# A streaming encoder step on eight cores: float32 products for the 72-column layers, and the own tokens scanned as nine blocks of eight

## The chip, the cores and the metric

One Trainium2 chip, all 8 cores, one program on each. The metric is the device time of the slowest core in microseconds. A core has TensorE (PE; its weight loads are listed as PEld), VectorE (DVE), ScalarE (ACT), GpSimd (POOL) and the DMA queue of SyncE (SP). The cores exchange nothing during the run.

## What is computed

One inference step of a one-layer encoder, for a prompt of 512 tokens and a sample of 64 tokens that share the weights (model width 1024, all data float32). After an RMS norm, one input projection gives an SSM input u, queries, keys, values and two gates. Then:

```python
# S5 mixer: 64 groups x 64 complex states, u in groups of 16 channels
s_t = abar * s_(t-1) + bbar @ u_t          # complex, per group
y   = re(c @ s_t) + d * u_t;  y = gelu(y);  y = y * sigmoid(y @ w_glu)
# sliding-window attention (16 heads, 4 kv heads, own chunk of 64 + 128 keys, sinks)
mixed = sigmoid(g_s) * (y @ p_ssm) + sigmoid(g_a) * (att @ p_att)
x = x + rmsnorm(mixed @ w_out)
x = x + rmsnorm(cross_attention(rmsnorm(x), 256 memory tokens) @ w_xo)
x = x + rmsnorm(square(relu(rmsnorm(x) @ w_ff1)) @ w_ff2)   # 1024 -> 4096 -> 1024
```

The outputs are the new x, the last keys and values, the last SSM states and the memory keys and values.

## The kernel before

**Tokens.** A core owns 72 tokens: 64 of the prompt (CH) and 8 of the sample (SOWN); OWN is 72. Each core has its own 72 columns go through all layers, and repeats for itself what it needs of the others: u of 384 earlier prompt tokens and of all sample tokens, and keys and values of its window. Input tiles are OWN_T (the own 72), E0_T, MIX_T, E1_T and E2_T (128 tokens each); each is normed on VectorE (`norm_sum`, `norm_scale` at L790, `norm_low` at L808) and multiplied by the eight U slabs at L1218, in that order.

**Slabs.** All weights come from HBM as 164 slabs of 128x1024 float32 (512 KB), in one fixed order (ORDER, L51): U, V, K, Q, GS and GA (gates), PATT, GLU, PSSM, OUT, MK, XQ, MV, XO, FF1 (32), FF2 (32). SP loads them into a ring of 12 buffers, which grows to 34 as other data die (MORE). A slab may be loaded when the one before it in its buffer has been used (`slab_done`). Ahead of some slabs SP waits for other things, such as `y_ps` after PSSM 2 and `mixl_ready` before XQ, and issues other transfers.

**Products of 16-bit halves.** A float32 weight w is used in two 16-bit halves. The high half is read in place as bfloat16 (`high`, the upper two bytes). The low half w - high is written as float16 over the lower two bytes, by VectorE (`lows`, L780) or GpSimd (`lows`, L400), as ON_POOL says. The activations are split too: the high part by ScalarE, the low part by VectorE (oH/oL, attH/attL, yH/yL, ygH/ygL, mixH/mixL, xH/xL, xaH/xaL, fH/fL). `tile` (L1164) then makes for each of eight 128x128 weight tiles three passes (high*high, high*low, low*high), or four where the last argument is True (PATT, GLU, PSSM, OUT, XO, FF2), all at L1173, into one of three PSUM banks that ScalarE or VectorE empties.

**The own scan.** VectorE makes bbar and the input norms, and then steps the 64 own tokens one after another: `step` (L886) is six small instructions on 32 pairs of groups in two independent halves (products at L889, sums at L895). Fifty steps stand ahead of the scores, with the norm and low half of the last input tile after steps 2 and 6 and the slab low halves of V, K and Q after every other step from 26 on; the last thirteen stand one in each round of the next stage. GpSimd first builds the powers of abar (L422 to L432), then steps the 8 sample tokens (L442 to L444), then makes low halves.

**Rounds.** The states brought in from earlier tokens are made by powers of abar and u: 16 rounds over pairs of groups, each with transposed powers (L1343), products (L1357), a gate slab on TensorE in twelve of them, and on VectorE the product with bbar (L952) and a sum (L942). Attention probabilities are then turned and multiplied (L1371 to L1396), the last two gate slabs and four PATT slabs follow, and then the SSM output (L1420, L1422), which needs the own states, `ch_ready` and `inject_ready`.

**Sub-layers.** After OUT, XO and FF2 comes `sub_layer`: squares, sums over features on TensorE (`total`, L1449), root, reciprocal, residual, and the next norm, whose result is split into xH and xL (L1113).

## Time and profile before

| | us |
|---|---|
| median of 3 runs | 524.43 (523.78 to 525.74) |
| span of the profiled execution (slowest core, core 2) | 519.3 |
| spans of the eight cores | 511.5 to 519.3 |
| mean granted TensorE clock of core 2 | 0.858 |

The profile's times run from the first to the last instruction of the slowest core. What the device takes beyond that span is in the median and not in the profile: 5.1 us here. A busy TensorE is not TensorE at its peak, because each matmul is shown with its whole pipeline length. "PEclk" is the granted clock as a share of 2.4 GHz: 1.00 is 2.4 GHz, 0.50 is 1.2 GHz. A float32 matmul leaves two matmul records and two weight-load records.

### The profile page before, as it was taken

To read this page: it belongs to the slowest core of one execution; us is meant where nothing else is said; L and a number is where in the kernel's file an instruction comes from. 1 tells how busy PE (TensorE), PEld (TensorE's weight loads), DVE (VectorE), ACT (ScalarE), POOL (GpSimd) and SP (SyncE) were. 2 spreads that over 40 slices of the span, in tenths; PEclk is the share of its full clock that TensorE was granted. 3 is DMA by queue.
4 is the path that set the end of the run, shared out by engine and by line. 5 is a ranking of instruction groups with operands and counts; after the bars stand their busy time and mean duration, and the time that the engine had idled before them with its cause. 6 is when DMAs were issued, how large, how long until landed. Compare 5 with 4: busy or idle time off the path is not lost.

```text
span 519.3 us, 12912 instructions; the slowest of 8 cores (511.5 to 519.3 us)
## 1 busy us (share of the span) xinstructions
PE 371.4 (72%) x5462; PEld 292.2 (56%) x5462; DVE 417.0 (80%) x873; ACT 133.4 (26%) x354; POOL 297.6 (57%) x194
## 2 busy tenths in 40 slices
PE   0676959381971688399999657599998736774995
PEld 0333544130661566276899657589546726764995
DVE  4786298999999949999865789969690788999982
ACT  4135841210010255133302303212302233341000
POOL 3499999955167301924432453756696634534990
PEclk9989879877795869788699887889998958799898
DMA  7970100066182527230266999996999999999100
GB/s 190 318 249 2 41 1 0 0 194 208 42 254 112 160 69 210 92 124 1 79 210 232 289 326 339 337 308 241 274 309 347 258 329 333 325 319 351 68 5 24
DMA packets 28601, 98.28 MB, mean 189 GB/s; under 512 B 4480, under 2 KB 5376, under 8 KB 28032
## 3 DMA queue, kind: packets, MB, share of 16 engines
q1 hardware_dynamic: 28544, 97.47, 58.2%
q8 instruction: 43, 0.70, 0.5%
q14 instruction: 14, 0.11, 0.1%
HBM read 94.20 MB, written 3.25 MB: 188 GB/s over the span
## 4 chain that ended last, share of the span: by engine, by line
DVE 48%; PE 36%; issue 7%; ACT 4%; DMA 3%; SPq 1%; DVEq 0%; ACTq 0%
PE ps L1173 19%; DVE own_s L895 12%; DVE raw L780 9%; DVE pp_own L889 6%; DVE x_stage L790 5%; PE ps L1493 4%; DMA raw<-in_slabs 3%; PE ps L1420 2%; DVE mb L952 2%; DVE fL L1141 2%; DVE r_b L942 2%; PE ps L1506 2%; DVE mem_x L790 2%; PE ps L1263 1%; DVE rroot L788 1%
## 5 line engine op out<-in xcount | busy, mean ns | idle before, releaser
L400 POOL TENSOR_TENSOR raw<-raw 128x1024 f16<-128x1024 f32 x76 | 204.2, 2699 | 163.2 <-DMA raw<-in_slabs 163.2
L780 DVE TENSOR_TENSOR raw<-raw 128x1024 f16<-128x1024 f32 x88 | 125.7, 1484 | 2.1 <-DMA raw<-in_slabs 2.1
L1218 PE MATMUL ps<-raw,hH 128*128 128x512 f16 (+3 forms) x160 | 56.0, 417 | 20.4 <-DVE hL L808 20.3
L895 DVE TENSOR_TENSOR own_s<-own_s,pp_own 128x32 f32<-128x32 f32 x252 | 69.6, 331 | 0.0
L1173 PE MATMUL ps<-xH,raw 128*128 128x72 f16 x640 | 36.1, 207 | 14.0 <-issue 9.1
L1173 PEld LDWEIGHTS ps<-xH,raw 128*128 128x128 bf16 (+1 forms) x640 | 35.5, 106 | 11.1 <-issue 6.0
L1218 PEld LDWEIGHTS ps<-raw,hH 128*128 128x128 f16 (+1 forms) x160 | 17.1, 107 | 43.9 <-DVE hL L808 21.5
L1173 PE MATMUL ps<-fH,raw 128*128 128x72 bf16 x512 | 35.8, 203 | 4.8 <-DVE raw L780 2.9
L1173 PE MATMUL ps<-xL,raw 128*128 128x72 f16 x320 | 35.8, 207 | 2.7 <-issue 2.7
L1173 PEld LDWEIGHTS ps<-fH,raw 128*128 128x128 bf16 (+1 forms) x512 | 35.4, 102 | 3.3 <-issue 3.3
L889 DVE TENSOR_TENSOR pp_own<-a_step,own_s 128x64 f32<-128x64 f32 x126 | 35.6, 324 | 1.7 <-ACT own_s L481 1.7
L1173 PEld LDWEIGHTS ps<-xL,raw 128*128 128x128 bf16 x320 | 33.2, 106 | 6.3 <-issue 6.2
L1173 PEld LDWEIGHTS ps<-fL,raw 128*128 128x128 bf16 (+1 forms) x512 | 35.4, 103 | 1.9 <-issue 1.9
L1173 PE MATMUL ps<-oH,raw 128*128 128x72 f16 x384 | 25.6, 213 | 15.0 <-DVE raw L780 15.0
L1173 PE MATMUL ps<-fL,raw 128*128 128x72 f16 x512 | 35.8, 203 | 0.0
L1218 PE MATMUL ps<-raw,hL 128*128 128x512 bf16 (+1 forms) x80 | 33.3, 416 | 0.0
L1173 PEld LDWEIGHTS ps<-oH,raw 128*128 128x128 bf16 (+1 forms) x384 | 23.4, 109 | 16.8 <-issue 15.8
L790 DVE SCALAR_TENSOR_TENSOR x_stage<-x_stage,vecs,rroot 128x128 f32<-128x128 f32 (+1 forms) x40 | 28.3, 776 | 0.2
L1357 PE MATMUL ps<-u_tok,turned 128*64 128x80 f32 x256 | 18.2, 270 | 12.2 <-DVE mb L952 9.2
L1173 PE MATMUL ps<-mmH,raw 128*128 128x256 f16 x128 | 23.9, 291 | 3.8 <-DVE raw L780 3.8
L1173 PE MATMUL ps<-oL,raw 128*128 128x72 f16 x192 | 24.3, 213 | 0.0
L1357 PEld LDWEIGHTS ps<-u_tok,turned 128*64 128x64 f32 x256 | 12.8, 156 | 19.0 <-issue 13.9
(282 smaller groups left out, 957.4 us busy)
## 6 DMA issues: line engine op xcount, KB each, us to landing
raw<-in_slabs SPq DMA_DIRECT2D x164, 512.0 KB, 11.7
x_stage<-in_x_tiles SPq DMA_DIRECT2D x4, 512.0 KB, 6.8
mem_x<-in_mem_tiles SPq DMA_DIRECT2D x2, 512.0 KB, 4.7
smk<-in_mem_k SPq DMA_DIRECT2D x1, 1024.0 KB, 14.1
smv<-in_mem_v SPq DMA_DIRECT2D x1, 1024.0 KB, 16.3
out_mem_k_new<-mkT SPq DMA_DIRECT2D x1, 1024.0 KB, 4.5
out_mem_v_new<-mv SPq DMA_DIRECT2D x1, 1024.0 KB, 8.2
bias<-in_bias SPq DMA_DIRECT2D x1, 864.0 KB, 4.4
```

Of the source, the lines that this page charges most:

```text
L400: g.tensor_tensor(low(t), raw[SLOT[t]][:], high(t), ALU.subtract).then_inc(low_pool, 1)
L780: v.tensor_tensor(low(t), raw[SLOT[t]][:], high(t), ALU.subtract).then_inc(low_dve, 1)
L790: last = v.scalar_tensor_tensor(x[:, k, 0:c], x[:, k, 0:c], vecs[:, gain, k:k + 1], rroot[:, 0:c], ALU.mult, ALU.mult)
L889: chain.mark(v.tensor_tensor(pp_own[:, :, :, r], a_step[:, :, :, r], own_s[:, t - 1, :, r].unsqueeze(1).broadcast_to([P, 2, 2, PAIRS // 2] ...
L895: chain.mark(v.tensor_tensor(own_s[:, t, :, r], own_s[:, t, :, r], by, ALU.add))
L942: last = v.tensor_reduce(r_b[:, c, 2 * o2_:2 * o2_ + 2].rearrange("p j c i -> p j (c i)"), mb[o2_ % 2][c][:], AX.X, ALU.add)
L952: last = v.tensor_tensor(mb[o2_ % 2][c][:], sums, b2, ALU.mult)
L1141: v.tensor_tensor(fL[:, j], f[j % 2][:], fH[:, j], ALU.subtract).then_inc(fl_ready, 1)
L1173: last = mm(out, w[:, c], x[:, k0 + k], start=(start and k == 0 and p == 0), stop=(stop and k == KT - 1 and p == len(parts) - 1))
L1218: last = mm(out[:, half], x[:, k], w[:, c], start=(k == 0 and p == 0), stop=(k == KT - 1 and p == 2))
L1357: last = mm(ps[64 * gi:64 * gi + 64, 6 + r // 2 % 2, o_:o_ + SLOTS * 16], turned[r % 3][:, c, 64 * gi:64 * gi + 64], u_tok[:, :, ch], star ...
L1493: last = mm(ps[:, 2 * m + half, :], x[:, k, m * P:(m + 1) * P], w[:, c], start=(k == 0 and p == 0), stop=(k == KT - 1 and p == 2))
```

## The change

- The slabs of U, V, K, MK and MV keep their 16-bit halves. For all others, 136 of 164, the weights are used as float32 straight from the buffer, `tile` makes one float32 product for each weight tile, and TensorE waits for the slab's transfer. No low half is made for them, and their activations are not split: h_own, q, y, yg, mix, xh, xa and f are used in float32.
- Of the low halves that stay, VectorE makes V, K, and the even ones of U, MK and MV; GpSimd makes the odd ones of U, MK and MV.
- The own and sample tokens are scanned together, as nine blocks of eight tokens (blocks 0 to 7 are the prompt's, block 8 the sample's). `local(j)` does step j in all nine blocks at once (products of 1152 elements, two sums of 576). Then the state at the end of each block is carried to the next with power 8 (`carried(b, b + 1, 7)`, seven times, 64 elements), and in the first seven rounds what each block lacks at step j is added in blocks 1 to 7 (448 elements). GpSimd no longer steps the sample tokens; it copies the eight powers into a_sub.
- The low halves of V and K are made ahead of the scan. The last input tile's norm stands after step 1, its low half after step 2.
- The own input tile goes into h_own and stays there, so two other buffers serve the other four tiles and SP waits for a low half only from the fourth tile on.
- GpSimd's clearing of ch_wide (it now shares its place with the scan's scratch) waits for the last `carried`.

```diff
-ON_POOL = [name in ("GS", "GA") or name == "PATT" and j not in (4, 6) or
-           name not in ("V", "K", "PATT") and (t % 3 == 1 if t >= SLAB["XQ", 0] else t % 2 == 1) for t, (name, j) in enumerate(SLAB_LIST)]
-LOW_COUNT = [sum(ON_POOL[i] == ON_POOL[t] for i in range(t + 1)) for t in range(NSLAB)]
+SPLIT = [name in ("U", "V", "K", "MK", "MV") for name, _ in SLAB_LIST]
+ON_POOL = [SPLIT[t] and name in ("U", "MK", "MV") and j % 2 == 1 for t, (name, j) in enumerate(SLAB_LIST)]
+LOW_COUNT = [sum(SPLIT[i] and ON_POOL[i] == ON_POOL[t] for i in range(t + 1)) for t in range(NSLAB)]
...
-STEPS_FIRST = 51
+SUB = 8
+BLOCKS = OWN // SUB
...
             def tokens(n):
-                if n >= 2:
+                if n >= 3:
                     sp.wait_ge(h_low, n - 1)
                 src = a["x_own"] if n == OWN_T else a["x_tiles"][n - 1]
-                sp.dma_start(x_stage[n % 2][:, :, 0:COLS[n]], src).then_inc(x_loaded[n], 16)
+                sp.dma_start(stage(n)[:, :, 0:COLS[n]], src).then_inc(x_loaded[n], 16)
...
             pool.wait_ge(bu_cp, 2 * KT)
-            for t in range(CH + 1, OWN):
-                seq(g.tensor_tensor(pp_smp[:], a_step[:], own_s[:, t - 1].unsqueeze(1).broadcast_to([P, 2, 2, PAIRS]), ALU.mult))
-                seq(g.tensor_tensor(own_s[:, t], own_s[:, t], pp_smp[:, 0], ALU.add))
-                last = g.tensor_tensor(own_s[:, t], own_s[:, t], pp_smp[:, 1, ::-1, :], ALU.add)
-                if t < OWN - 1:
-                    seq(last)
-                else:
-                    last.then_inc(smp_done, 1)
+            for part, c in ((0, 0), (1, 1)):
+                g.tensor_copy(a_sub[:, :, part], powers[:, c, :, 1:SUB + 1].rearrange("p r t -> p t r"))
+            g.tensor_scalar(a_sub[:, :, 2], powers[:, 1, :, 1:SUB + 1].rearrange("p r t -> p t r"), -1.0, None,
+                            ALU.mult).then_inc(sub_powers, 1)
             while todo[0] < SLAB["GA", 5]:
...
+            pool.wait_ge(fixed, 1)
             g.memset(ch_wide[:], 0.0).then_inc(tabs_clear, 1)
...
-            halves = [(Chain(dve, s_), slice(r0, r0 + PAIRS // 2)) for s_, r0 in ((low_pairs_seq, 0), (high_pairs_seq, PAIRS // 2))]
+            lows(SLAB["GS", 0])
+            by_block = own_s[:].rearrange("p (b j) c r -> p b j (c r)", j=SUB)
+            swapped = pp[:, 1].rearrange("p b (c r) -> p b c r", c=2)[:, :, ::-1]
             dve.wait_ge(bu_cp, 2 * KT)
 
-            def step(t):
-                for chain, r in halves:
-                    chain.after()
-                    chain.mark(v.tensor_tensor(pp_own[:, :, :, r], a_step[:, :, :, r],
-                                               own_s[:, t - 1, :, r].unsqueeze(1).broadcast_to([P, 2, 2, PAIRS // 2]), ALU.mult))
-                for part in range(2):
-                    for chain, r in halves:
-                        by = pp_own[:, 0, :, r] if part == 0 else pp_own[:, 1, ::-1, r]
-                        chain.after()
-                        chain.mark(v.tensor_tensor(own_s[:, t, :, r], own_s[:, t, :, r], by, ALU.add))
-
-            for t in range(1, STEPS_FIRST):
-                step(t)
-                if t == 2:
-                    norm_scale(4)
-                if t == 6:
-                    norm_low(4)
-                if t > 24 and t % 2 == 0:
-                    lows(SLAB["GS", 0], 1)
-            lows(SLAB["GS", 0])
+            def local(j):
+
+                wide = [P, 2, BLOCKS, 2 * PAIRS]
+                seq(v.tensor_tensor(pp[:], a_step[:].rearrange("p i c r -> p i (c r)").unsqueeze(2).broadcast_to(wide),
+                                    by_block[:, :, j - 1].unsqueeze(1).broadcast_to(wide), ALU.mult))
+                seq(v.tensor_tensor(by_block[:, :, j], by_block[:, :, j], pp[:, 0], ALU.add))
+                to = by_block[:, :, j].rearrange("p b (c r) -> p b c r", c=2)
+                return v.tensor_tensor(to, to, swapped, ALU.add)
+
+            def carried(b0, b1, j):
+
+                n = b1 - b0
+                came = by_block[:, b0 - 1:b1 - 1, SUB - 1]
+                v.tensor_tensor(pp[:, 0, 0:n].rearrange("p b (c r) -> p b c r", c=2),
+                                a_sub[:, j, 0].unsqueeze(1).unsqueeze(1).broadcast_to([P, n, 2, PAIRS]),
+                                came.rearrange("p b (c r) -> p b c r", c=2), ALU.mult)
+                seq(v.tensor_tensor(pp[:, 1, 0:n], a_sub[:, j, 1:3].rearrange("p c r -> p (c r)").unsqueeze(1).broadcast_to([P, n, 2 * PAIRS]),
+                                    came, ALU.mult))
+                to = by_block[:, b0:b1, j]
+                seq(v.tensor_tensor(to, to, pp[:, 0, 0:n], ALU.add))
+                to = to.rearrange("p b (c r) -> p b c r", c=2)
+                return v.tensor_tensor(to, to, swapped[:, 0:n], ALU.add)
+
+            seq(local(1))
+            norm_scale(4)
+            seq(local(2))
+            norm_low(4)
+            for j in range(3, SUB - 1):
+                seq(local(j))
+            last = local(SUB - 1)
+            last.then_inc(smp_done, 1)
+            dve.wait_ge(smp_done, 1)
+            dve.wait_ge(sub_powers, 1)
+            for b in range(1, BLOCKS - 1):
+                seq(carried(b, b + 1, SUB - 1))
...
-                if STEPS_FIRST + o2_ < CH:
-                    step(STEPS_FIRST + o2_)
+                if o2_ < SUB - 2:
+                    seq(carried(1, BLOCKS - 1, o2_))
+                elif o2_ == SUB - 2:
+                    carried(1, BLOCKS - 1, o2_).then_inc(fixed, 1)
...
-            lows(SLAB["FF1", 5])
-            for h in range(4):
-                dve.wait_ge(xah_ready, h + 1)
-                for cols, src in mixed_values(h):
-                    last = v.tensor_tensor(xaL[:, 2 * h:2 * h + 2, cols], src, xaH[:, 2 * h:2 * h + 2, cols], ALU.subtract)
-            last.then_inc(xal_ready, 1)
-            lows(SLAB["FF1", 13])
-            sub_layer(1, G_X_POST, G_FF_PRE, (SLAB["FF1", 14], SLAB["FF1", 15]))
+            lows(SLAB["XO", 0])
+            sub_layer(1, G_X_POST, G_FF_PRE)
             for j in range(32):
                 dve.wait_ge(*emptied(TILE["FF1", j]))
-                if j >= 2:
-                    dve.wait_ge(fl_ready, j - 1)
-                v.tensor_tensor(f[j % 2][:], relu[j % RELUS][:], relu[j % RELUS][:], ALU.mult).then_inc(f_ready, 1)
-                lows(SLAB["FF1", 20] + j // 2, 1)
-                if j:
-                    hidden_low(j - 1)
-            hidden_low(31)
-            lows(NSLAB)
+                v.tensor_tensor(f[:, j], relu[j % RELUS][:], relu[j % RELUS][:], ALU.mult).then_inc(f_ready, 1)
...
             def slab_ready(t):
-                pe.wait_ge(low_pool if ON_POOL[t] else low_dve, LOW_COUNT[t])
-
-            def tile(n, t, xh, xl, four, cols=OWN, k0=0, start=True, stop=True):
+                if SPLIT[t]:
+                    pe.wait_ge(low_pool if ON_POOL[t] else low_dve, LOW_COUNT[t])
+                else:
+                    pe.wait_ge(w_loaded[SLOT[t]], 16 * USES[t])
+
+            def tile(n, t, x, x_low=None, cols=OWN, k0=0, start=True, stop=True):
 
                 slab_ready(t)
-                hi, lo = high(t), low(t)
                 out = bank(n, cols)
+                parts = [(high(t), x), (high(t), x_low), (low(t), x)] if SPLIT[t] else [(raw[SLOT[t]], x)]
                 for k in range(KT):
                     c = slice(k * P, (k + 1) * P)
-                    parts = [(hi, xh), (hi, xl), (lo, xh)] + ([(lo, xl)] if four else [])
-                    for p, (w, x) in enumerate(parts):
-                        last = mm(out, w[:, c], x[:, k0 + k], start=(start and k == 0 and p == 0),
+                    for p, (w, x_) in enumerate(parts):
+                        last = mm(out, w[:, c], x_[:, k0 + k], start=(start and k == 0 and p == 0),
                                   stop=(stop and k == KT - 1 and p == len(parts) - 1))
                 last.then_inc(slab_done, 1)
...
-            tiles("FF1", 0, 32, xH, xL, False, ready=(hl_ready, 4))
+            tiles("FF1", 0, 32, xh, ready=(hf_ready, 4))
...
-                    tile(n, SLAB["FF2", 4 * j + s], fH, fL, True, k0=8 * s, start=(s == 0), stop=(s == 3))
+                    tile(n, SLAB["FF2", 4 * j + s], f, k0=8 * s, start=(s == 0), stop=(s == 3))
```

## Rows read from the trace of the kernel before

**Rows 1.** The page: busy us (share of the span) and instructions of each engine
```profile
PE 371.4 (72%) x5462; PEld 292.2 (56%) x5462; DVE 417.0 (80%) x873; ACT 133.4 (26%) x354; POOL 297.6 (57%) x194
```

**Rows 2.** The page: the chain that ended last, shares of the span by line
```profile
PE ps L1173 19%; DVE own_s L895 12%; DVE raw L780 9%; DVE pp_own L889 6%; DVE x_stage L790 5%; PE ps L1493 4%; DMA raw<-in_slabs 3%; PE ps L1420 2%; DVE mb L952 2%; DVE fL L1141 2%; DVE r_b L942 2%; PE ps L1506 2%; DVE mem_x L790 2%; PE ps L1263 1%; DVE rroot L788 1%
```

**Rows 3.** Windows: stretch, length, PE, PEld, DVE, ACT, POOL busy (x), PEclk, DMA share, GB/s
```profile
118.70:131.10 12.40, 0.00 (x0) 0.00 (x0) 12.40 (x53) 1.01 (x1) 5.77 (x3) 0.67 0.50 173
146.90:177.60 30.70, 15.03 (x289) 13.48 (x286) 30.70 (x85) 2.72 (x11) 20.07 (x11) 0.72 0.48 159
185.00:236.00 51.00, 39.73 (x605) 30.00 (x606) 45.93 (x141) 19.28 (x62) 17.78 (x9) 0.84 0.41 125
277.60:336.10 58.50, 39.78 (x929) 38.47 (x928) 49.50 (x83) 16.13 (x44) 27.04 (x14) 0.87 0.96 312
336.10:405.60 69.50, 65.33 (x590) 47.49 (x590) 44.61 (x55) 14.10 (x42) 45.08 (x12) 0.94 0.92 294
430.30:480.30 50.00, 33.42 (x865) 32.58 (x866) 44.60 (x79) 15.82 (x64) 22.71 (x11) 0.88 0.99 328
480.30:512.70 32.40, 32.40 (x930) 32.40 (x930) 24.50 (x20) 2.20 (x9) 26.26 (x2) 0.93 0.08 31
```

**Rows 4.** Windows: L1173 on PE alone, within FF2: length, busy (x), PEclk, DMA share, GB/s
```profile
484.80:512.00 27.20, 27.20 (x842) 1.00 0.02 4
```

**Rows 5.** The line L1420: ns min/median/max, first and last start us, form
```profile
L1420 PE MATMUL ps<-own_s,c_wide x128: 283/300/307, 261.4 to 277.1; 128*32 128x72 f32 x128
```

**Rows 6.** Timeline of L1506 and L1449 (start, length), and the line L1506 as in rows 5
```profile
396.53 1.06 PE L1506 MATMUL ps<-px,smv 128*128 128x128 f32 x4
...
401.04 0.61 PE L1506 MATMUL ps<-px,mv 128*128 128x128 f32 x4
...
346.45 0.53 PEld L1449 LDWEIGHTS ps<-tsum,ones 128*128 128x128 f32 x4
...
L1506 PEld LDWEIGHTS ps<-px,mv x32: 187/192/338, 395.7 to 403.9; 128*128 128x128 f32 x32
L1506 PE MATMUL ps<-px,mv x32: 274/276/423, 395.8 to 404.1; 128*128 128x128 f32 x32
```

**Rows 7.** Windows, as rows 3: attention, the gap before FF1, FF1's first products
```profile
236.00:242.40 6.40, 6.09 (x44) 3.96 (x43) 6.10 (x16) 2.49 (x12) 1.37 (x2) 1.00 0.01 3
242.40:253.40 11.00, 11.00 (x56) 7.58 (x54) 10.76 (x13) 1.25 (x5) 10.38 (x8) 0.50 0.00 0
417.50:430.30 12.80, 2.43 (x9) 1.76 (x9) 11.88 (x18) 4.10 (x9) 5.90 (x3) 0.50 1.01 342
430.30:433.50 3.20, 3.20 (x54) 3.20 (x55) 1.28 (x2) 0.60 (x3) 1.90 (x1) 0.50 0.97 398
433.60:437.00 3.40, 3.40 (x109) 3.40 (x108) 3.29 (x5) 2.08 (x10) 1.84 (x1) 1.00 0.88 284
```

**Rows 8.** Timeline (start, length) of VectorE and GpSimd: first scan step, norm, last power
```profile
79.56 1.03 DVE L889 TENSOR_TENSOR pp_own<-a_step,own_s 128x64 f32<-128x64 f32 x2 [1.69 <-ACT own_s L481]
...
89.95 10.53 DVE L790 SCALAR_TENSOR_TENSOR x_stage<-x_stage,vecs,rroot 128x128 f32<-128x128 f32 x8
...
101.08 0.29 POOL L432 TENSOR_TENSOR a_pow<-disc 128x32 f32<-128x32 f32 x1
```

**Rows 9.** Timeline of VectorE: a low half, the end of the softmax, two rounds
```profile
129.70 1.28 DVE L780 TENSOR_TENSOR raw<-raw 128x1024 f16<-128x1024 f32 x1
...
182.63 0.17 DVE L917 TENSOR_SCALAR negm<-mx 128x9 f32<-128x9 f32 x1
...
227.20 0.88 DVE L952 TENSOR_TENSOR mb<-ps,bbar 128x320 f32<-128x320 f32 x2
...
229.50 0.88 DVE L952 TENSOR_TENSOR mb<-ps,bbar 128x320 f32<-128x320 f32 x2
```

**Rows 10.** The chain in order of time, between XO and FF1: start, us, what
```profile
424.64 1.82 DVE raw L780
...
427.94 2.31 DVE xL L1113 x2
```

More of the change, by code:

```diff
@@ L184, in build @@
             ("disc", [P, 19, PAIRS]))
-        (ident, ones, vecs, small, a_pow, a_step, pp_own, pp_smp, start, final, h_tmp, eps, halfpi, root, rroot, sq_sum, mx, negm, den, esink,
+        (ident, ones, vecs, small, a_pow, a_step, start, final, h_tmp, eps, halfpi, root, rroot, sq_sum, mx, negm, den, esink,
          sinks, pick, pow_core, h_part, o) = row(
             o, ("ident", [P, P]), ("ones", [P, P]), ("vecs", [P, len(VECS), KT]), ("small", [P, 5, PAIRS]),
-            ("a_pow", [P, 2, PAIRS]), ("a_step", [P, 2, 2, PAIRS]), ("pp_own", [P, 2, 2, PAIRS]), ("pp_smp", [P, 2, 2, PAIRS]),
+            ("a_pow", [P, 2, PAIRS]), ("a_step", [P, 2, 2, PAIRS]),
             ("start", [P, 2, 2, PAIRS]), ("final", [P, 4, PAIRS]), ("h_tmp", [P, 2, 2, PAIRS]), ("eps", [P, 1]), ("halfpi", [P, 1]),
@@ L226, in build @@
         assert SMK_END <= A_END
-        fH, fL, f0, f1, *relu, tsum, _ = row(B0, ("fH", [P, FF // P, OWN], BF16), ("fL", [P, FF // P, OWN], F16), ("f0", [P, OWN]), ("f1", [P, OWN]),
-                                          *[(f"relu{i}", [P, OWN]) for i in range(RELUS)], ("tsum", [P, 2, OWN]))
+        f, *relu, tsum, _ = row(B0, ("f", [P, FF // P, OWN]), *[(f"relu{i}", [P, OWN]) for i in range(RELUS)], ("tsum", [P, 2, OWN]))
         def more(off, *numbers):
@@ L289, in bank, with stage @@
             return ps[:, n % 3, 0:cols]
+        def stage(n):
+            return h_own if n == OWN_T else x_stage[(n - 1) % 2]
         def h_of(t, n):
@@ L374, in _ @@
                     sp.wait_ge(slab_done, SLAB["PSSM", 7] + 1)
-                    sp.wait_ge(mixl_ready, 8)
+                    sp.wait_ge(mix_ready, 8)
                     sp.wait_ge(stored, 16 * 5)
@@ L685, in _ @@
                 tile_out(("GLU", j), yg[:, j], ACT.Sigmoid)
-                if j:
-                    act.wait_ge(yg_ready, j)
-                    copy(ygH[:, j - 1], yg[:, j - 1]).then_inc(ygh_ready, 1)
-            act.wait_ge(yg_ready, 8)
-            copy(ygH[:, 7], yg[:, 7]).then_inc(ygh_ready, 1)
-            mem_root(0)
-            for j in range(8):
-                act.wait_ge(mix_ready, j + 1)
-                copy(mixH[:, j], mix[:, j]).then_inc(mixh_ready, 1)
-                if j == 3:
-                    mem_high(0)
-                    mem_squares(1)
+            mem_root(0)
+            mem_high(0)
+            mem_squares(1)
             def mem_keys(j0, j1):
@@ L771, in _ @@
             v = nc.vector
-            todo = [t for t in range(NSLAB) if not ON_POOL[t]]
+            todo = [t for t in range(NSLAB) if SPLIT[t] and not ON_POOL[t]]
             def lows(until, most=1000):
@@ L965, in _ @@
             over_channels(rounds - 1)
-            for chain, _ in halves:
-                chain.after()
+            dve.wait_ge(fixed, 1)
             dve.wait_ge(m_sum, rounds)
@@ L1185, in tiles @@
                         pe.wait_ge(*emptied(n - 3))
-                    tile(n, SLAB[name, j], xh, xl, four, cols)
+                    tile(n, SLAB[name, j], x, x_low, cols)
             def squares(n, src, cols):
@@ L1328, in gate_tile @@
                 name, j = GATES[i]
-                tiles(name, j, j + 1, oH, oL, False)
+                tiles(name, j, j + 1, h_own)
             for i in range(GATES_FIRST):
@@ L1407, in _ @@
                 gate_tile(i)
-            tiles("PATT", 0, PATT_FIRST, attH, attL, True, ready=(att_ready, 1))
+            tiles("PATT", 0, PATT_FIRST, q, ready=(atth_ready, 1))
             pe.wait_ge(own_done, 1)
@@ L1424, in _ @@
                     last.then_inc(y_ps, 1)
-            tiles("PATT", PATT_FIRST, 8, attH, attL, True)
-            pe.wait_ge(yl_ready, 1)
-            for j in range(8):
-                tiles("GLU", j, j + 1, yH, yL, True)
+            tiles("PATT", PATT_FIRST, 8, q)
+            pe.wait_ge(gelu_ready, 1)
+            tiles("GLU", 0, 8, y)
             for j in range(8):
@@ L1433, in _ @@
                     squares(5, msq, P)
-                    pe.wait_ge(ygl_ready, 8)
-                tiles("PSSM", j, j + 1, ygH, ygL, True)
+                    pe.wait_ge(yg_ready, 8)
+                tiles("PSSM", j, j + 1, yg)
             def mem_keys(j0, j1):
-                tiles("MK", j0, j1, mmH, mmL, False, cols=NMEM)
+                tiles("MK", j0, j1, mmH, mmL, cols=NMEM)
             squares(6, msq, P)
-            tiles("OUT", 0, 8, mixH, mixL, True, ready=(mixl_ready, 8))
+            tiles("OUT", 0, 8, mix, ready=(mix_ready, 8))
             def total(n):
@@ L1457, in _ @@
             mem_keys(6, 8)
-            tiles("XQ", 0, 8, xH, xL, False, ready=(hl_ready, 2))
+            tiles("XQ", 0, 8, xh, ready=(hf_ready, 2))
             for j in (5, 6, 7):
```

119 lines of the change are left out of this document (32 added, 87 removed).

## The prediction

> **What bounds the kernel now.** I read the page first. VectorE is busy 80% of the span and TensorE 72% [rows 1], but no engine bounds every stage, so I read the chain by line, then the stages, then the shapes. In the chain 12% + 6% are the own tokens' scan (L895, L889), 9% the low halves of weight slabs (L780), 19% slab products (L1173) [rows 2]. By stage [rows 3]: from 146.9 to 177.6 us TensorE works 15.0 of 30.7 us, since the low halves of Q stand between scan steps on VectorE. From 185 to 236 TensorE and VectorE share the limit. From 277.6 to 480.3 the DMA engines are 84 to 100% busy. From 480.3 to 512.7 TensorE is busy throughout at a DMA share of 0.08: transfers are done (480.3 + 0.08 x 32.4 = 483), 16-bit products are left.
>
> **Price of a slab.** A slab is eight 128x128 weight tiles against 72 columns. At 2.4 GHz a 16-bit pass starts each 27.2/842 = 32.3 ns [rows 4], so a slab costs 0.78 us in three passes, 1.03 us in four. No row shows a float32 product of this shape in a stream, so I bound it. A float32 product leaves two records. With 32-column weights and 72 or 64 moving columns, L1420's 128 records and, between them, as many of L1422 run from 261.4 to 277.1 us: 62 ns each [rows 5]. With 128-column weights and 128 moving columns four take 0.61 us and one alone 0.276, so they start 0.33/3 = 0.111 us apart. With 128-column weights and 72 columns there is one place, the sum over features at 346.45 us: its four loads take 0.53 us and one such load 0.19 us, so they start 0.34/3 = 0.11 us apart [rows 6]. The load of 128 float32 columns therefore sets the pace even when only 72 columns stream. Ends: 62 and 111 ns a record; I take 111, the row of the same shape. A slab is 16 records: 1.78 us at 2.4 GHz. At 1.2 GHz four take 1.06 us and one 0.423 [rows 6]: 213 ns a record, 3.41 us a slab.
>
> So the change trades VectorE and GpSimd time (136 of 164 slab low halves go, those of Q, both gates, PATT, GLU, PSSM, OUT, XQ, XO, FF1 and FF2, with the high and low halves of their activations) for TensorE time on 136 slabs: from 0.78 or 1.03 to at least 1.78 us each.
>
> **Which clock.** TensorE was granted 2.4 GHz in 236 to 242.4 us, then 1.2 GHz for 242.4 to 253.4 us, though it was busy 11.00 of 11.00 us: that is attention, small float32 products between loads and copies. FF1's start shows the other case: 1.2 GHz after the gap between sub-layers, 54 16-bit passes in 3.2 us, then 2.4 GHz with 109 in 3.4 us [rows 7]. A 128-column float32 stream also got the clock back: four took 1.06 us at 396.53 and 0.61 us at 401.04 [rows 6]. The new slabs stream 72 columns through the array for some 60 of each 111 ns and wait for a load in the rest. That is nearest to attention, so I take it that they keep the level at which they start, and do not win 2.4 GHz back. Stretches of 16-bit work (MK, MV), of L1506 and of L1420/L1422 do.
>
> **The sum, by stage, in the profiled execution's time.** Its span is 519.3 us; the median of the runs is 524.4, so 5.1 us lie around it and are added last.
> - To 118.7 us (TensorE done with the last input tile [rows 3]): kept. Before the last norm VectorE today does two steps, 9.4 us held up by GpSimd's powers, and the norm 10.5 us, until those powers end at 101.4 [rows 8]. Now four low halves and one wide step stand there, some 13 us under the same hold-up, and only one wide step (3 us) instead of four narrow ones between norm and the low half that TensorE waits for. That comes out within 2 us of today.
> - V and K today wait 12.4 us for a low half and then take until 146.9, 15.8 us, their first part at 1.2 GHz. They now start at once and warm: 13.3 us, to 132.
> - Q: 8 x 1.78 = 14.2, to 146. The whole scan must fit beside it. Nine blocks at once: by 1.28 us for 1024 elements [rows 9], products of 1152 are 1.4 us and sums of 576 0.75 us, so 7 steps x 2.9 = 20 us, and seven single carries of four small instructions (0.17 us [rows 9]) 5 us. VectorE is done near 127 us. GpSimd's three copies of powers come right behind its 101 us. Both lie under TensorE's V, K, Q; if that cover went, they would cost up to 25 us.
> - Scores and softmax as today, 11 us, with the two gates (3.6) under the softmax: to 157. Today the softmax ends at 182.8 [rows 9].
> - 16 rounds. A round is 2.30 us with a 0.78 us slab on TensorE; so 3.3 us with a float32 one (12 rounds). On VectorE some 1.7 us (0.88 of products [rows 9] and about as much of sums), plus four instructions of 448 elements (2.5 us) in seven rounds: 4.2 us. 7 x 4.2 + 3 (start state, denominator) + 5 x 3.3 + 4 x 1.75 = 56, to 213. Today 51. The memset of ch_wide now waits for the carries (seventh round), with only the inject work behind it, which waits for the rounds anyway.
> - Attention as now, 17.5 [rows 3, 7], to 231. Two gates and four PATT slabs at 1.2 GHz: 20.5, to 251. SSM output 16.2 [rows 5] + 2 for its start at 1.2 GHz: to 269, against 277.6 [rows 3].
> - 28 slabs (PATT, GLU, PSSM, OUT): 49.8, and 5.5 for squares and short waits: to 325. Today the same takes 58.5 us, DMA-bound [rows 3].
> - MK to the end of cross-attention: 69.5 us [rows 3] + 8 x 1.0 for XQ, - 2.5 for low halves: to 400. XO 14.2: 414.
> - The gap between the sub-layers: 12.8 us [rows 7] less a low half of 1.2, one of 1.8 and the split of the input, 2.3 [rows 10]: 8, to 422. The clock falls in it as today (0.50).
> - FF1 and FF2: 64 x 3.41 = 218, to 640. A slab of 524 kB arrives every 1.6 us at 328 GB/s [rows 3], so DMA is no limit; VectorE has one small product a tile left.
> - Tail, 512.7 to 519.3, 6.6: 647, + 5.1 = **652 us**.
> The input tiles' loads lose one wait (h_low) on the SP queue, so the third is issued early, and nothing on the path waits for it today. SP's wait for the mixed values (mix_ready) is as old as the one it replaces.
>
> **Rivals.**
> *The clock comes back.* Then the six slabs cost 10.7, the SSM output 16.2, FF 114: 652 - 9.8 - 2 - 104 = 536 us. For it: TensorE is never without an instruction in FF, and today FF1 regains the clock in 3.3 us. Against it: attention, and that this stream leaves the array empty nearly half of the time. The Trainium skill states this rival in TensorE: Matmul & The Clock Gate (The HAM clock gate): "the default state is throttled, and activity releases the throttle". By a plain reading FF would run at 2.4 GHz; the attention rows do not agree with so plain a reading.
> *The load is hidden* (the other side). If in a long stream the next load runs under the current product, a record is 62 ns as in rows 5 and a slab 0.99 us. It decides below 1.6 us a slab, the pace of the transfers. TensorE then catches up with the DMA: the SSM output ends near 247 us, and the dense transfers that today follow it (277.6 to 483, 205 us) end at 452; + 1 slab + tail 6.6 + 5.1 = 465 us. Against it: the four loads 0.11 us apart [rows 6]. The Trainium skill says in FP8 and Floating Point Precision (TensorE Precision Notes) that true FP32 takes four passes through the array; four passes of 32.3 ns are 1.03 us a slab, this rival's size, where [rows 6] give 1.78.
> *More runs at 1.2 GHz.* If a short wait also drops the clock under Q, the 28 slabs, XQ or XO, each slab there costs 1.63 us more: up to 52 x 1.63 = 85, 737 us. For it: any of the waits between them may be enough on the slowest core of eight.
> That the change does not do what it says is not one: types and loops in the diff are plain.
>
> **Numbers.** Chances: forecast 0.74, clock returns 0.12, load hidden 0.06, more at 1.2 GHz 0.08. The forecast's own range is 625 to 690 (front part +-15, rounds at 1.2 GHz up to +25). Reaching some way towards both slow cases: 605 to 715; the two cheaper cases are left out. A measurement here tells 0.5% (2.6 us) from nothing. Faster: 0.06 + 0.02 of the 536 case; same 0.02; slower 0.90.
>
> **What would show it.** Right: records of L1173 0.11 us apart at 2.4 and 0.21 at 1.2 GHz; clock 0.5 through FF1 and FF2; scan gone from the chain; negm near 157 us (today 182.6); DMA share about 0.4 in FF. Wrong: records 62 ns apart, or clock 1.0 within a few us of FF1's start; VectorE, not TensorE, still late at the scores.

## The result

The changed kernel takes 684.26 us (median of 4 runs, 682.78 to 686.01) where the kernel before took 524.11 (4 runs, 521.86 to 525.74): a ratio of 1.304, 95% interval 1.298 to 1.311. The forecast was 652 in a range of 605 to 715. The profiled execution took 683.6 us with a span of 681.6, so 2.0 us lie around its span, not 5.1. The eight spans are 672.1 to 681.6 us, the mean clocks 0.716 to 0.727. All rows of the changed kernel below are of core 7, the slowest. Medians are of all runs of a kernel; in some of its executions the cores of one die run longer at a lower granted clock, and the ratios leave those out.

The page of the changed kernel, parts 1, 2 and 4:

```profile
PE 615.7 (90%) x3798; PEld 534.4 (78%) x3798; DVE 227.4 (33%) x438; ACT 118.1 (17%) x297; POOL 129.7 (19%) x112
...
PEclk9989896997555555599999999975555555555555
DMA  8901006792222200639999999896555550000000
...
PE ps L1113 59%; DVE x_stage L758 4%; PE ps L1296 3%; PE ps L1431 3%; PE ps L1158 3%; DMA raw<-in_slabs 2%; PE ps L1282 2%; PE ps L1359 2%; PE ps L1444 1%; DVE raw L748 1%; PE ps L1239 1%; PE ps L1324 1%; PE ps L1325 1%; PE ps L1254 1%; PE ps L1361 1%
```

VectorE is down from 417 to 227 us busy and GpSimd from 298 to 130 [rows 1]: the trade happened. TensorE went from 371 to 616 us, and L1113, the slab products, are 59% of the chain; L1173 was 19% [rows 2]. The clock line says the rest: two long stretches of 5, one in slices 11 to 17 (rounds, attention and the six slabs behind it) and one from slice 28 to the end (FF1 and FF2), in whose second half the DMA share is 0.

The chain of waits in order of time (start, us, what), from V to FF:

```profile
121.13 7.67 PE ps L1239 x72
128.80 19.75 PE ps L1113 x176
...
160.49 1.28 ACT L616
...
162.66 0.81 PE ps L1296 x8
163.47 0.62 PE ps L1282 x2
164.09 0.74 PE ps L1296 x8
164.83 3.62 PE ps L1113 x16
...
267.74 20.68 PE ps L1113 x96
...
304.65 21.59 PE ps L1113 x192
...
432.24 14.53 PE ps L1113 x128
...
455.87 218.74 PE ps L1113 x1024
```

A slab in float32 is x16 (sixteen matmul records). Two prices stand there: 128 records in 14.53 us and 192 in 21.59 are 0.11 us each (XO; PATT and GLU), 96 in 20.68 and 1024 in 218.74 are 0.21 us each. Within the rounds one slab takes 3.62 us, and TensorE's two pairs of turning and products 2.5 more, so a round is 6.15 us (163.47 to the same row at 169.61 and on).

The stretches as windows of TensorE (length, busy, PEclk, DMA share, GB/s): K and Q, first gates, the wait for the softmax, rounds, attention, six slabs, and (behind the omitted lines) XO, the gap, FF1 and FF2:

```profile
128.80:148.50 19.70, 19.70 (x177) 1.00 0.79 221
154.40:158.20 3.80, 3.80 (x38) 1.00 0.16 43
158.20:162.70 4.50, 0.68 (x7) 0.78 0.63 189
162.70:247.00 84.30, 83.50 (x509) 0.50 0.23 76
247.00:267.70 20.70, 20.70 (x99) 0.50 0.00 1
267.70:288.40 20.70, 20.70 (x98) 0.50 0.44 130
...
432.20:446.80 14.60, 14.56 (x130) 1.00 0.93 265
446.80:455.80 9.00, 1.86 (x8) 0.72 1.00 339
455.90:674.60 218.70, 218.70 (x1025) 0.50 0.27 82
```

The clock falls in two short waits in which TensorE does next to nothing: 0.68 of 4.50 us ahead of the rounds, 1.86 of 9.00 ahead of FF1. It does not come back in 84 us of rounds nor in 219 us of FF1 and FF2, though TensorE is busy 99% and 100% of them. Of the signs that the prediction named, the DMA share in FF1 and FF2 is 0.27 and not 0.4, since the last transfers land near their middle.

### The profile page after: what moved, and what is told of

The parts are those of the page before. It is cut to its first block, busy times and chain, and to the rows that moved or that the text cites. A ratio compares the mean times of both kernels' runs of the same rounds, so it can differ in the third digit from the quotient of the medians.

```text
span 681.6 us, 8951 instructions; the slowest of 8 cores (672.1 to 681.6 us)
## 1 busy us (share of the span) xinstructions
PE 615.7 (90%) x3798; PEld 534.4 (78%) x3798; DVE 227.4 (33%) x438; ACT 118.1 (17%) x297; POOL 129.7 (19%) x112
## 4 chain that ended last, share of the span: by engine, by line
PE 81%; DVE 10%; ACT 3%; DMA 2%; issue 2%; SPq 1%; DVEq 0%; ACTq 0%
PE ps L1113 59%; DVE x_stage L758 4%; PE ps L1296 3%; PE ps L1431 3%; PE ps L1158 3%; DMA raw<-in_slabs 2%; PE ps L1282 2%; PE ps L1359 2%; PE ps L1444 1%; DVE raw L748 1%; PE ps L1239 1%; PE ps L1324 1%; PE ps L1325 1%; PE ps L1254 1%; PE ps L1361 1%
## 5 line engine op out<-in xcount | busy, mean ns | idle before, releaser
L1113 PE MATMUL ps<-xh,raw 128*128 128x72 f32 x640 | 123.9, 392 | 1.9 <-DVE xh L1071 1.9
L1113 PEld LDWEIGHTS ps<-xh,raw 128*128 128x128 f32 x640 | 123.7, 305 | 2.1 <-DVE xh L1071 2.1
L1113 PE MATMUL ps<-f,raw 128*128 128x72 f32 x512 | 109.4, 421 | 0.0
L1113 PEld LDWEIGHTS ps<-f,raw 128*128 128x128 f32 x512 | 109.3, 333 | 0.0
L1113 PE MATMUL ps<-h_own,raw 128*128 128x72 f32 x384 | 69.6, 363 | 0.0
L1113 PEld LDWEIGHTS ps<-h_own,raw 128*128 128x128 f32 x384 | 66.8, 273 | 2.2 <-issue 2.0
L394 POOL TENSOR_TENSOR raw<-raw 128x1024 f16<-128x1024 f32 x12 | 27.1, 2262 | 125.4 <-DMA raw<-in_slabs 125.4
L937 DVE TENSOR_TENSOR mb<-ps,bbar 128x320 f32<-128x320 f32 x32 | 14.2, 486 | 43.6 <-PE ps L1296 43.6
L758 DVE SCALAR_TENSOR_TENSOR x_stage<-x_stage,vecs,rroot 128x128 f32<-128x128 f32 x32 | 25.0, 849 | 0.1
L748 DVE TENSOR_TENSOR raw<-raw 128x1024 f16<-128x1024 f32 x16 | 21.6, 1399 | 2.6 <-DMA raw<-in_slabs 2.6
L1113 PE MATMUL ps<-mmH,raw 128*128 128x256 f16 x128 | 21.4, 273 | 0.2 <-DVE raw L748 0.2
L1113 PE MATMUL ps<-q,raw 128*128 128x72 f32 x128 | 21.2, 348 | 0.0
```

Source lines behind the costliest of these rows:

```text
L394: g.tensor_tensor(low(t), raw[SLOT[t]][:], high(t), ALU.subtract).then_inc(low_pool, 1)
L748: v.tensor_tensor(low(t), raw[SLOT[t]][:], high(t), ALU.subtract).then_inc(low_dve, 1)
L758: last = v.scalar_tensor_tensor(x[:, k, 0:c], x[:, k, 0:c], vecs[:, gain, k:k + 1], rroot[:, 0:c], ALU.mult, ALU.mult)
L937: last = v.tensor_tensor(mb[o2_ % 2][c][:], sums, b2, ALU.mult)
L1113: last = mm(out, w[:, c], x_[:, k0 + k], start=(start and k == 0 and p == 0), stop=(stop and k == KT - 1 and p == len(parts) - 1))
```

## The experiments

Ratios are against the kernel before, each on the same chip.

**Are both halves of the change to blame?** First the scan alone, on the kernel before; it leaves the 16-bit products as they were.

```diff
-            for t in range(1, STEPS_FIRST):
-                step(t)
...
+            lows(SLAB["Q", 0])
...
+            for j in range(3, SUB - 1):
+                seq(local(j))
...
+            for b in range(1, BLOCKS - 1):
+                seq(carried(b, b + 1, SUB - 1))
+            lows(SLAB["GS", 0])
```

> The block scan alone, 16-bit products and all low halves kept. My theory: the 30% come from the float32 products only, and the scan change by itself is a gain. The scan ends some 25 us earlier on VectorE, but the low halves of Q and of the gates then stand ahead of the softmax, and behind the rounds the transfers bound the time as before, so that the gain shrinks: about 508 us (range 492 to 522), ratio 0.97. Rival (the block form costs in the rounds what it saves at the scan, since each of its carries over 448 elements stands between two rounds that VectorE already bounds): 522 to 530, no difference.

516.15 us, ratio 0.982 (0.978 to 0.987): a gain, less than forecast. Then the float32 products with the old scan:

```diff
-            seq(local(1))
...
-            for b in range(1, BLOCKS - 1):
-                seq(carried(b, b + 1, SUB - 1))
+            for t in range(1, STEPS_FIRST):
+                step(t)
```

> The changed kernel with the scan of before (step by step, the last 13 steps between the rounds), float32 products kept. My theory: the float32 products are the whole loss and the scan hides nothing of it; the step by step scan ends near 165 us, the softmax 11 us behind it instead of 161, so the rounds start some 15 us later, and all else stays: 684 + 15 = 699 us (range 690 to 712), and the 12 gate rounds take 6.15 us each again at 1.2 GHz. Rival (the block scan itself costs something, for example the later ch_wide memset or the carries in the rounds hold TensorE): under 684.

685.16 us, ratio 1.308 (1.303 to 1.312), where the whole change has 1.304. My 699 was wrong: beside a float32 Q and float32 gates (V and K keep their 16-bit halves) the block scan is worth nothing measurable. The end of the softmax (negm; start, length), of the changed kernel and of this one:

```profile
159.02 0.17 DVE L902 TENSOR_SCALAR negm<-mx 128x9 f32<-128x9 f32 x1
```
```profile
159.95 0.17 DVE L884 TENSOR_SCALAR negm<-mx 128x9 f32<-128x9 f32 x1
```

Today it is at 182.63 [rows 9]. What cleared VectorE ahead of the softmax was the low halves that went, Q's on VectorE and, as the runs on Q below suggest, the gates' on GpSimd; with them gone, the fifty narrow steps fit beside TensorE too. So the float32 products are the whole loss.

**What paces a record?** FF1 and FF2 alone with 128 instead of 72 moving columns (`wide`); the added ones lie behind in the buffer, and what they give is not read. The code lines are cut at "...".

```diff
...
-                        last = mm(out, w[:, c], x_[:, k0 + k], ...
+                        last = mm(out, w[:, c], wide(x_, k0 + k) if ff else x_[:, k0 + k], ...
```

> The changed kernel, with 128 instead of 72 moving columns in every product of FF1 and FF2 (the 56 added columns are those that lie behind in the buffer, and what they give is not read). Theory: the load of the 128 float32 weight columns sets the pace, so that the added columns cost nothing (213 ns a record at 1.2 GHz, 111 at 2.4), and the fuller stream brings the clock back as the 16-bit stream of the kernel before did within 3.4 us: 64 slabs x 1.78 = 114 us and a few us at 1.2 GHz, total about 583 us (range 574 to 600). Rival 1 (a record costs its columns on top of the load): a record at 1.2 GHz takes some 213 + 2 x 56/1.2/2 = 260 ns, 2048 of them 532 us less what the clock gives back; slower than 684 if it stays at 1.2 GHz. Rival 2 (columns are free but the clock stays at 1.2 GHz): 684.

580.48 us, ratio 1.108 (1.104 to 1.112): 104 us gained by adding work. (The expectation counts 2048 records in FF1 and FF2; there are 1024, so its first rival stood at 266 us for them, and 117 us were measured.) Two windows of its core 3, the start of FF1 and the rest (all engines, as in rows 3):

```profile
456.00:460.00 4.00, 4.00 (x25) 4.00 (x24) 0.23 (x1) 0.23 (x1) 0.00 (x0) 0.60 1.00 360
...
465.00:570.00 105.00, 105.00 (x943) 105.00 (x942) 7.99 (x30) 8.65 (x36) 0.00 (x0) 1.00 0.43 139
```

105.00/943 = 111 ns a record with 128 columns, what XO's records take with 72, so those 56 columns cost nothing. And the clock came back within 6 us of FF1's start at 453.75. From the other side, FF1 cut to 64 of 128 weight columns and FF2 to 16 of 72 moving ones; this kernel leaves out half of FF1's outputs and 56 tokens of FF2:

```diff
...
+                        if SLAB_LIST[t][0] == "FF1":
+                            wc, o_ = w[:, k * P:k * P + 64], out[0:64]
+                        if SLAB_LIST[t][0] == "FF2":
+                            o_, xc = out[:, 0:16], x_[:, k0 + k, 0:16]
```

> A measurement of the disputed pace. The changed kernel, but FF1 uses only 64 of the 128 weight columns of each tile (half of its outputs are left out), and FF2 only 16 of the 72 moving columns (56 tokens are left out). Theory (a record takes the longer of the load of its weight columns and the stream of its moving columns): FF1's records take about 120 ns at 1.2 GHz and 62 at 2.4 (72 columns, as the record of 62 ns with 32 weight columns showed), FF2's 213 ns at 1.2 and 111 at 2.4 although only 16 columns stream. FF1's stream then leaves hardly a gap, so the clock should come back in it: FF1 32 us and a few. FF2 starts at 2.4 GHz: 57 us if it keeps it, total 555; 109 us if a thin stream lets it fall, total 607. Rival (a record costs load plus columns): FF2 well under 213 ns a record at 1.2 GHz, FF1 well over 120.

602.72 us in a single run. Timeline of its core 0 in FF1 and FF2, and windows within each:

```profile
454.12 34.77 PE L1118 MATMUL ps<-xh,raw 128*64 128x72 f32 x512 [1.91 <-DVE xh L1071]
488.82 105.07 PE L1118 MATMUL ps<-f,raw 128*128 128x16 f32 x512
```
```profile
462.00:486.00 24.00, 24.00 (x388) 1.00 1.00 326
...
490.00:500.00 10.00, 10.00 (x64) 0.68 1.00 347
...
500.00:590.00 90.00, 90.00 (x424) 0.50 0.07 28
```

Half of the weight columns: 24.00/388 = 62 ns, the price of [rows 5]. Less than a quarter of the moving columns: 90.00/424 = 212 ns at 1.2 GHz, what 72 columns take there. So the load of 128 weight columns sets the 111 ns (at 2.4 GHz), and a stream of 16, 72 or 128 columns runs beside it and adds nothing. The 62 ns with 64 weight columns can be the stream of 72 columns or half a load (56 ns, estimated as half of 111); that [rows 5] have 62 ns with 32 weight columns speaks for the stream, but no run here separates the two. FF1 got 2.4 GHz back by itself, some 5 us after its start; FF2 started at 2.4 GHz, never waited, and still lost it some 5 us later (0.68 in the second window). The Trainium skill says in TensorE: Matmul & The Clock Gate (Weight-path perf modes) that the fast weight load is off when the weights are FP32; the trace agrees, with 111 ns against 32.3 ns for the same tile in 16 bits [rows 4].

**What does the level at the start do?** Extra 16-bit products of 256 columns around the gap (`burst(n, ...)` makes n of them), FF1 and FF2 unchanged at 72 columns:

```diff
...
+            burst(6, ps[:, 6, 0:2 * P])
             total(2)
+            burst(24, ps[:, 6, 0:2 * P])
             total(3)
+            burst(12, ps[:, 6, 0:2 * P])
             tiles("FF1", 0, 32, xh, ready=(hf_ready, 4))
```

> The changed kernel, with 42 extra 16-bit products of 256 columns on TensorE around the gap between XO and FF1 (into a bank that nobody reads), so that the engine streams in the gap. FF1 and FF2 themselves are unchanged. Theory: their 218.7 us are 1024 products of two records at 1.2 GHz, and a float32 stream keeps the level at which it starts; started at 2.4 GHz it takes 64 slabs x 1.78 = 114 us, so 684 - 105 + about 1 = 580 us (range 572 to 590), records 111 ns apart, granted clock 1.0 to the end. Rival 1 (the 72-column float32 stream cannot hold 2.4 GHz and drops again): between 600 and 684. Rival 2 (the pace is not the clock but something else, transfers or the issue of instructions): 684 with a clock of 1.0.

Median 682.04, but the slowest core hides what happened. Spans and mean clocks by core:

```profile
core 0: 570.8 us, clock 0.868
core 1: 566.8 us, clock 0.874
core 2: 679.8 us, clock 0.717
core 3: 679.1 us, clock 0.712
core 4: 674.2 us, clock 0.730
...
core 7: 570.3 us, clock 0.872
```

The same window in FF1 and FF2, on core 0 and on core 2 (all engines), and TensorE alone on core 0 around FF1's start at 449.05:

```profile
455.00:560.00 105.00, 105.00 (x943) 105.00 (x942) 8.44 (x32) 9.08 (x38) 0.00 (x0) 1.00 0.48 154
```
```profile
455.00:560.00 105.00, 105.00 (x494) 105.00 (x494) 7.00 (x30) 6.91 (x30) 0.00 (x0) 0.50 0.49 163
```
```profile
449.00:451.00 2.00, 2.00 (x15) 0.66 1.03 367
```

One program, one instruction stream, two prices: 111 and 213 ns a record. Cores 1 and 7 entered FF1 at 2.4 GHz. Core 0 entered it at 1.2 GHz, right behind the filler, and was back at 2.4 GHz some 1.2 us later (0.66 in this window, 1.00 from 451 on). All three then kept it to the end of FF2. The other five entered at 1.2 GHz and stayed there; on cores 4, 5 and 6 the clock fell within the last filler. Which cores gain is not fixed: in the six executions it was three to five, and not the same ones. A longer filler, 60 products right ahead of FF1 and nothing in the gap, should then bring all eight over:

```diff
             total(3)
+            warm = ones[:].bitcast(BF16)
+            for _ in range(60):
+                mm(ps[:, 6, 0:2 * P], warm[:, 0:P], warm[:, 0:2 * P], start=True, stop=True, skip_group_check=True)
```

> The changed kernel with 60 extra 16-bit products of 256 columns right ahead of FF1 (a bank nobody reads), FF1 and FF2 unchanged with 72 columns. Theory (a float32 stream of 72 columns keeps the level at which it starts): the extra products bring 2.4 GHz back before FF1 on every core, and FF1 and FF2 then run 114 us; 684 - 104.7 + 6.4 to 12.8 for the burst, less the wait for the input that it hides (2 us) = about 586 us (range 582 to 592). Rival (it is luck of the core: a 72-column stream loses the clock later on some cores): slowest core 600 to 690, at different places on different cores.

583.43 us, ratio 1.116 (1.108 to 1.124), all spans of the profiled execution between 575.3 and 578.9. On each of the eight the clock was back before FF1 began. Its core 4 (timeline of TensorE):

```profile
449.40 8.48 PE L1452 MATMUL ps<-ones 128*128 128x256 bf16 x60
457.71 57.29 PE L1113 MATMUL ps<-xh,raw 128*128 128x72 f32 x512
514.84 57.34 PE L1113 MATMUL ps<-f,raw 128*128 128x72 f32 x512
```

8.5 us of products that compute nothing save 101 us. The same ahead of the rounds, in the wait for the softmax:

```diff
             for i in range(GATES_FIRST):
                 gate_tile(i)
+            warm = ones[:].bitcast(BF16)
+            pe.wait_ge(*emptied(TILE["Q", 7]))
+            for _ in range(40):
+                mm(ps[:, 0, 0:2 * P], warm[:, 0:P], warm[:, 0:2 * P], start=True, stop=True, skip_group_check=True)
```

> The changed kernel, with 40 extra 16-bit products of 256 columns on TensorE behind the first two gate slabs, where it waits for the end of the softmax; nothing else changed. Theory (the clock falls in that wait, and the rounds stay at 1.2 GHz only because they start there): the rounds run at 2.4 GHz, 31 us are saved, 684 to about 653 us (range 645 to 662), feed-forward as before at 1.2 GHz. Rival 1 (a round with 72-column float32 products and its waits cannot hold 2.4 GHz): the clock falls again within the rounds, 665 to 684, at different rounds on different cores. Rival 2 (VectorE bounds the rounds anyway once TensorE is fast): about 668.

660.42 us, ratio 1.257 (1.249 to 1.266), 24 us less than the changed kernel. Windows of its core 0, rounds until 190 and after (columns as in rows 3):

```profile
170.00:186.00 16.00, 15.85 (x168) 13.58 (x169) 15.48 (x33) 5.25 (x20) 0.00 (x0) 1.00 0.48 163
186.00:190.00 4.00, 2.50 (x29) 1.87 (x29) 3.93 (x8) 2.74 (x5) 0.00 (x0) 1.00 0.36 131
190.00:215.00 25.00, 25.00 (x148) 21.00 (x148) 14.15 (x31) 4.00 (x12) 4.88 (x2) 0.50 0.25 85
```

The rounds started at 2.4 GHz and kept it for the first seven gate slabs. In them TensorE is nearly always busy beside VectorE's 15.48 of 16.00 us; then it waits 0.6 us for VectorE and 0.9 us for ScalarE, and the clock is down from 190 on. What holds ScalarE is no exponential, but a load of its function table and the sigmoid of the first gates:

```profile
186.46 1.28 ACT L628 ACT_TABLE_LOAD   x1
187.76 0.68 ACT L628 ACTIVATE gate_s<-gate_s 128x576 f32<-128x576 f32 x1
```

Cores 3 and 7 passed that wait at 2.4 GHz and lost it some 8 us later, on core 7 behind a wait of 2.1 us. So rival 1 holds for the second half, theory for the first. Last, all float32 slabs with 128 moving columns:

```diff
...
+                        width = cols if SPLIT[t] or k0 + k == rows - 1 else P
+                        moving = x_[:, k0 + k] if width == cols else flat[:, (k0 + k) * OWN:(k0 + k) * OWN + P]
```

> The changed kernel, with 128 instead of 72 moving columns in every float32 product of a slab but those of the last of the feature blocks (7 of 8 in the one-slab layers, 31 of 32 in the two feed-forward layers); the added columns' results are not read. Theory (the load of the weights paces, columns up to 128 are free, and a fuller stream brings the clock back): feed-forward 114 us as with the wide products there alone (580.5), and now the clock also comes back in the rounds and before the SSM output: 12 rounds some 2.6 us shorter and six slabs 9.8 us shorter, about 543 us (range 535 to 560). Rival (the waits between the products of a round keep the clock down, however wide the slab between them): 570 to 580.

Median 561.19, ratio 1.069 (1.060 to 1.078). The median lies just outside my range of 535 to 560. In the profile cores 6 and 7 were granted 0.81 from about 260 to 420 us and end at 559, and the metric is theirs; the other six end at 529.8 to 536.8, below my 543. Each of the five executions has two or four such cores, also those behind the ratio, so the forecast with all eight at the higher clock stays open. On core 3 the rounds run at 0.97:

```profile
165.00:215.00 50.00, 46.23 (x483) 37.99 (x482) 41.84 (x89) 17.66 (x56) 4.88 (x2) 0.97 0.37 127
```

The clock fell in the wait for the softmax here too (0.52 in 163 to 165 us on core 3), but it was back at 165 us, and the rounds with their waits held it to about 210 us, when the slabs between the waits had 128 columns.

**Where does a float32 slab pay?** Where its low half stands on the path: Q, ahead of the softmax on VectorE. The block scan with only Q's eight slabs in float32:

```diff
+SPLIT = [name != "Q" for name, _ in SLAB_LIST]
...
+            tiles("Q", 0, 1, h_own, None, False, free=(v_cp, 2))
+            tiles("Q", 1, 8, h_own, None, False)
```

> The scan in blocks with 16-bit products everywhere but in Q, whose eight slabs are float32 (so their low halves, half of them on VectorE and half on GpSimd, go). Theory (a float32 slab pays only where the low half of it stood on the path, which is at Q, ahead of the softmax on VectorE, and costs 1.0 us of TensorE more per slab): against the block scan alone (516.2 us) some 5 to 12 us of low halves and waits leave the front, which TensorE's 8 us partly hide: about 509 us (range 500 to 517), ratio to the kernel before 0.97. Rival (the transfers from 270 us on bound the end, and what the front gains is lost there, or TensorE at Q becomes the bound): 514 to 520.

507.24 us, ratio 0.966 (0.961 to 0.971): faster than both kernels. The fourth corner, Q alone with the old scan (the diff is that of Q, on the kernel before):

> The kernel before with only Q in float32 and the scan step by step, as before: the fourth corner of a square with the kernel before, the block scan alone (0.982) and block scan and Q (0.966). Theory (with Q's low halves gone the step by step scan fits beside TensorE's V, K and Q, as it did with all products in float32, 685.2 against 684.3; its last steps cost VectorE in the rounds about what the carries cost there): about 509 us, ratio 0.970, so that the block scan adds nothing to it. Rival (the scan of 50 steps still ends last ahead of the softmax, so that the block form is worth as much here as alone, 1.8% ): about 517 us, ratio 0.984.

510.59 us, ratio 0.976 (0.970 to 0.982), between the two forecasts. The softmax's end in the two (slowest core of each):

```profile
161.60 0.17 DVE L936 TENSOR_SCALAR negm<-mx 128x9 f32<-128x9 f32 x1
```
```profile
168.59 0.17 DVE L923 TENSOR_SCALAR negm<-mx 128x9 f32<-128x9 f32 x1
```

Here the narrow steps did end last, by 7 us, of which about 1% of the time (5 us) arrives at the end, at the edge of what the two intervals separate. With Q, the gates and all the rest in float32 they cost 1 us (159.95 against 159.02 above). The lines of VectorE in 108 to 160 us show why, for all products in float32 with the old scan (first) and for Q alone with it:

```profile
L865 DVE TENSOR_TENSOR own_s<-own_s,pp_own 128x32 f32<-128x32 f32 x176 | 24.7, 195 | 0.0
```
```profile
L901 DVE TENSOR_TENSOR own_s<-own_s,pp_own 128x32 f32<-128x32 f32 x146 | 33.7, 284 | 0.0
```

The same instruction takes 195 ns where GpSimd is idle (busy 0.00 of 125 to 155 us) and 284 ns where it makes the gates' low halves (19.0 of the same 30 us). The Trainium skill says in GPSIMD Engine Reference (Specifications) that GpSimd's SBUF interfaces are shared with VectorE, with contention where a VectorE instruction has two SBUF inputs, as these have; the rows agree. The run with Q alone shows it instruction by instruction (timeline of GpSimd, then of VectorE):

```profile
134.59 1.90 POOL L406 TENSOR_TENSOR raw<-raw 128x1024 f16<-128x1024 f32 x1 [1.40 <-DMA raw<-in_slabs]
```
```profile
133.91 0.53 DVE L901 TENSOR_TENSOR own_s<-own_s,pp_own 128x32 f32<-128x32 f32 x4
...
134.63 2.22 DVE L901 TENSOR_TENSOR own_s<-own_s,pp_own 128x32 f32<-128x32 f32 x4
```

Four sums take 0.53 us, and 2.22 us where a low half of GpSimd (1.90 us) begins at the same moment: some 1.7 us of VectorE's time for each. The other low halves in 130 to 140 us, on this core and on cores 0, 3 and 6, have such a group beside them too. No run removes GpSimd's work alone, so the cause is read from where the two meet, not isolated. Then both gates in float32 as well, with 128 moving columns (diff against the block scan with Q):

```diff
-SPLIT = [name != "Q" for name, _ in SLAB_LIST]
+SPLIT = [name not in ("Q", "GS", "GA") for name, _ in SLAB_LIST]
...
-                tiles(name, j, j + 1, oH, oL, False)
+                tiles(name, j, j + 1, h_own, None, False)
```

> The block scan with Q and both gates in float32, 24 slabs, their products with 128 moving columns (but the last of eight blocks), all else in 16 bits. Theory (a float32 slab costs 1.0 us more of TensorE, and pays only where VectorE or GpSimd holds the path): in the rounds VectorE is the bound, 4.1 us a round with the carries against 3.3 us of TensorE with a float32 slab at 2.4 GHz, so the gates are free there, and their 16 low halves on GpSimd gone; 2 to 4 us lost at the gates outside. About 508 us (range 500 to 518), the same as with Q alone (507.2). Rival 1 (the wait for the softmax drops the clock and the rounds start at 1.2 GHz, 6.15 us each until the wide stream brings it back): 515 to 535. Rival 2 (GpSimd's low halves slow VectorE's carries): 495 to 500.

512.5 us, ratio 0.978 (0.967 to 0.988): no better than Q alone, perhaps 1% worse. The gates are about free, as forecast, and no more.

## Why the prediction came out 32 us short

The span was forecast at 647 and measured at 681.6, 35 us more. By the prediction's own stages (us):

| stage | forecast | measured |
|---|---|---|
| V, K and Q: end | 146 | 148.5 |
| start of the rounds | 157 | 162.7 |
| 16 rounds | 56 | 84 |
| attention | 17.5 | 20.9 |
| six slabs | 20.5 | 20.7 |
| SSM output | 18 | 16.2 |
| 28 slabs, squares | 55.3 | 53.9 |
| MK to cross-attention | 75 | 73.6 |
| XO, gap | 14.2, 8 | 14.5, 9.1 |
| FF1 and FF2 | 218 | 218.7 |
| tail | 6.6 | 7.0 |

- **Price of a slab: right.** 111 ns a record at 2.4 GHz and 213 at 1.2, chosen by the row of the same shape. The rival of a hidden load (62 ns) is refuted: with 128 weight columns, 128 moving columns cost no more and 16 no less.
- **Which clock: right for FF1 and FF2, not applied to the rounds.** The step said of the new slabs that "they keep the level at which they start". FF1 and FF2 did (0.50 for 218.7 us), and the long filler shows the same at the other level (1.00 for 114 us). Two things limit the rule: with the short fillers core 0 rose 1.2 us after FF1's start, right behind the filler, and in the rounds the level was lost again at a later wait. Rival "the clock comes back" would have given 536 (a span of 531); wide products, with which it does come back, gave spans of 529.8 to 536.8 on six cores. Left to itself, the 72-column stream did not bring it back on any core. The reason that the prediction gave, an array left empty nearly half of the time, fits the wide and the thin stream, but no run isolates it.
- **The rounds: the step that failed.** "so 3.3 us with a float32 one (12 rounds)" prices TensorE's part of all twelve gate rounds at 2.4 GHz (seven of them then bound by VectorE at 4.2), without asking at which level they start. They start behind the wait for the softmax, where TensorE works 0.68 of 4.50 us, and so at 1.2 GHz: twelve rounds of 6.15 us. The term is 84 us instead of 56, 28 of the 35 us. It stood in the range only ("rounds at 1.2 GHz up to +25"). By the rule of the step just before it, it should have been the central value.
- **Front.** The rounds start 5.7 us late. Q ended 2.5 us late, and 3.7 us lie between negm at 159.02 and the first product of a round, which I had left out: on ScalarE two copies (c_part) end at 160.48, the table load (L616) takes 1.28 us, and only then come the first exponentials. Attention, which starts and stays at 1.2 GHz, takes 3.4 us more than [rows 7] gave, where it began at 2.4.
- **The scan.** I said that it would leave the chain, and it did. I costed the block form and never asked whether the old form would fit too; it does (685.16 against 684.26). The prediction's number did not depend on it, but the reader would have taken the block scan for a reason.
- **Around the span** 2.0 us instead of 5.1.

## What to carry to other kernels

Price a change of TensorE's work at the level its stretch starts at, and look for that at the wait ahead of it: waits of 4.5 us for a softmax and 9 us for a norm set the clock behind them here, and filler in them gave back 24 and 101 us. Before giving up 16-bit halves, ask for each layer whether the low half is on the path: at Q it was (2.4% gained alone, 3.4% with the block scan), while FF1 and FF2 only lost (82.4 us before [rows 3, 7], 114 at best in float32). A float32 slab costs 1.0 us more than three 16-bit passes when both run at 2.4 GHz, and 2.6 us more when it runs at 1.2. Where a float32 stream runs at 1.2 GHz, wider moving operands or 8 us of filler in the wait ahead of it are cheap to try. And look at what GpSimd does beside narrow steps on VectorE: a low half of 1.9 us there cost VectorE 1.7.

## What the hardware showed unasked

- More columns made the stream faster: with 128 instead of 72, FF1 and FF2 took 117 us instead of 219 (60.0 and 57.3 us on core 3).
- A stream without a gap can lose the clock: with 16 moving columns it fell from 2.4 to 1.2 GHz some 5 us after the start of FF2, with no wait in it.
- Cores with the same program part at such a point. In the profiled execution with short fillers three cores of eight ended over 100 us ahead of the rest, and the metric, the slowest core, showed none of it.
